# Skip product on TensorE diagonals, state decay in VectorE's addition, a later norm in the SSD loop, and weights loaded a stage earlier, in a two-layer hybrid backbone

**Profile.** How to read it: one execution, slowest core, us unless ns; L and a number is a source line. 1 busy time by engine, 2 the same in 40 slices (tenths; PEclk the granted TensorE clock), 3 DMA queues, 4 the chain that set the end, 5 groups by cost and what they waited for, 6 DMA issues and landing times.

```text
span 2870.1 us, 44383 instructions; the slowest of 8 cores (2842.8 to 2870.1 us)
## 1 busy us (share of the span) xinstructions
PE 2307.2 (80%) x15253; PEld 1248.5 (44%) x15432; DVE 1719.6 (60%) x3024; ACT 1228.1 (43%) x2408; POOL 594.4 (21%) x606
## 2 busy tenths in 40 slices
PE   2487666886678979999997966677657897999998
PEld 2364443433345435555543644443324443444444
DVE  1624764568665286666668457655867527666665
ACT  1434665667475131111124456674756713111112
POOL 1312121057530040000003122102746003000000
PEclk9798997876789999999998989888669998999999
...
DMA packets 103493, 144.88 MB, mean 50 GB/s; under 512 B 8296, under 2 KB 73192, under 8 KB 103280
## 3 DMA queue, kind: packets, MB, share of 16 engines
...
...
## 4 chain that ended last, share of the span: by engine, by line
PE 50%; DVE 16%; issue 11%; ACT 11%; DMA 6%; POOL 5%; POOLq 0%; DVEq 0%; ACTq 0%; SPq 0%
PE ps L984 15%; PE ps L952 15%; PE ps L917 6%; ACT W_PTa L1715 4%; DMA Y_wm<-w_mod 2%; PE ps L759 2%; PE ps L443 2%; POOL X_C L1787 1%; DVE Wz_syb L1215 1%; PE ps L405 1%; DVE Y_ntmp L1041 1%; PE ps L742 1%; DMA W_wx<-w_in 1%; DVE Wz_su L1286 1%; ACT X_mh L1584 1%
## 5 line engine op out<-in xcount | busy, mean ns | idle before, releaser
L952 PE MATMUL ps<-H_hT,Y_wu 128*128 128x512 bf16 (+1 forms) x2258 | 483.6, 370 | 16.0 <-POOL H_hT L1917 7.9
L984 PE MATMUL ps<-Y_hid,Y_wd 128*128 128x512 bf16 (+1 forms) x2258 | 480.8, 368 | 15.7 <-DVE X_xT L1410 11.7
L1740 ACT ACTIVATE Y_rl<-ps 128x512 f32<-128x512 f32 (+1 forms) x288 | 162.4, 573 | 685.3 <-PE ps L952 675.0
L1410 DVE SCALAR_TENSOR_TENSOR X_xT<-ps,C_modp,X_xT 128x512 f32<-128x512 f32 (+1 forms) x576 | 402.0, 718 | 43.4 <-PE ps L984 5.6
L1386 DVE TENSOR_TENSOR Y_hid<-Y_rl 128x512 bf16<-128x512 f32 (+1 forms) x288 | 195.5, 685 | 278.6 <-ACT Y_rl L1740 278.5
L952 PEld LDWEIGHTS ps<-H_hT,Y_wu 128*128 128x128 bf16 x2304 | 227.0, 99 | 262.7 <-issue 19.2
L984 PEld LDWEIGHTS ps<-Y_hid,Y_wd 128*128 128x128 bf16 x2304 | 224.6, 98 | 259.8 <-issue 19.2
L917 PE MATMUL ps<-Y_yT,H_wo 128*128 128x512 bf16 (+1 forms) x850 | 179.9, 372 | 3.3 <-DVEq L385 2.5
L1463 ACT ACTIVATE W_nsq<-X_xT 128x4096 bf16<-128x4096 f32 (+1 forms) x19 | 63.5, 3344 | 204.2 <-PE ps L405 126.1
L1715 ACT ACTIVATE W_PTa<-ps 128x1024 bf16<-128x1024 f32 x160 | 147.9, 1065 | 3.0 <-PE ps L891 2.7
L1927 POOL DMA_DIRECT2D Y_wu<-w_up x16 | 14.2, 889 | 605.4 <-PE ps L917 353.2
...
## 6 DMA issues: line engine op xcount, KB each, us to landing
...
```

What stands on the lines that cost most here:

```text
L952: mm = pe.matmul(ps[fc][:, 0:n], lhsT=wu[sl % 2][:, k, fc * 128:(fc + 1) * 128], rhs=hT[:, k, s0:s0 + n], start=k == 0, stop=k == 7)
L984: mm = pe.matmul(ps[4 + c % 4][:, 0:n], lhsT=wd[sl % 2][:, fc, c * 128:(c + 1) * 128], rhs=hid[step % 2][:, fc, 0:n], start=fc == 0, stop= ...
L1410: dve.scalar_tensor_tensor(out=xT[:, c, s0:s0 + n], in0=ps[4 + c % 4][:, 0:n], scalar=modp[l][:, 40 + c, j:j + 1], in1=xT[:, c, s0:s0 + n] ...
L1740: act.activation(out=rl[fc][:, 0:n], in_=ps[fc][:, 0:n], func=AF.Relu)._wait_ge(*at("f_up", l, step, fc)).then_inc(*sig("f_rl", l, step, fc))
```

**Old kernel.**

| | us |
|---|---|
| median of 3 runs | 2877.0 (2874.1 to 2992.3) |
| the profiled execution | 2872.1 |
| its span on the slowest core (2842.8 to 2870.1 over the eight) | 2870.1 |

**Task.**

```
xbc = silu(depthwise_conv(p['ssd_xbc'], conv_w, conv_b))      # -> xs, bm, cm
dt  = softplus(p['ssd_dt'] + dt_bias);  la = dt * a_head
# per chunk and direction:
w      = exp(a_end - acum) * dt
h_new  = exp(a_end) * h + einsum('bhs,bhsp,bhsn->bhpn', w, xc, bc)
scores = einsum('bhtn,bhsn->bhts', cc, bc) * seg * dt
y      = einsum('bhts,bhsp->bhtp', scores, xc) + exp(acum) * einsum('bhtn,bhpn->bhtp', cc, h)
# both directions added, then
y = (y + d_skip[:, None] * xs).reshape(bsz, n, SSD_WIDTH)
return rms_norm(y * silu(p['ssd_z']), norm_g)
```

**Patch.** It has six parts.

1. The product of x with D leaves GpSimd. VectorE once per layer makes diagonals of D, in a high part `dgh` and a low part `dgl` (`dve_s_diag`), and TensorE adds both times x to A in PSUM: 24 matmuls per step where there were 8.
2. The state's decay leaves GpSimd: VectorE multiplies by the decay and adds the product in one operation per head, four of 64 columns.
3. The SSD loop is put in another order. `sxw` goes to GpSimd; `su` of step s - 1 is made after both halves of PT, in front of y; the second sum of `sDT` of a step stands one step later on GpSimd; ScalarE makes the norm of step s - 2 at the head of step s, takes exponential 1 ahead of 0, and puts the output between the pairs. TensorE transposes the result of step s - 1 between the two halves of A.
4. `wx` is loaded in the mLSTM's loop and `wa` in the SSD's, with the areas laid out anew.
5. In the opening, x has eight buffers and is transposed first, with modulation groups after blocks 3, 5, 7 and 9; the norm product of tile i - 1 follows the copies of tile i. Modulation groups 4 to 11 move from the gate stage into the V loop, after blocks 3, 5, ... 17, with loads 6 to 11 issued in GpSimd's part of that loop, and `wg` and `mw0` are loaded later.
6. SyncE takes part in no meeting; it waits for the attention's end before it loads `xT` again.

```diff
+    MOD_AFTER = (3, 5, 7, 9)
...
-        for fg in range(4):
-            pe.wait_ge(*at(f"ld_wm0{fg}", fg))
...
+                if tb in MOD_AFTER:
+                    fg = MOD_AFTER.index(tb)
+                    pe.wait_ge(*at(f"ld_wm0{fg}", fg))
+                    if fg >= 2:
+                        pe.wait_ge(*at("mod_add", 0, fg - 2))
+                    pe_mod(pe, 0, fg, wm[fg], ps[6 + fg % 2])
...
+            if l == 0 and c % 2 == 1 and c > 1:
+
+                fg = 4 + (c - 3) // 2
+                pe.wait_ge(*at(f"ld_wm0{fg % 2}", fg))
+                pe_mod(pe, 0, fg, wm[fg % 2], ps[3][:, 8 * (fg - 4):8 * (fg - 3)])
...
             for g in range(2):
+                if g == 1 and s > 0:
+                    pe_s_out(pe, l, s - 1)
                 pe.wait_ge(*at("s_PT", l, s, g))
                 for h in range(4):
                     hh = g * 4 + h
...
+                    pe.matmul(ps[3][:, hh * 64:(hh + 1) * 64], lhsT=sPT[g][:, h * 128:(h + 1) * 128], rhs=x_, start=True, stop=False)
+                    pe.matmul(ps[3][:, hh * 64:(hh + 1) * 64], lhsT=dgh[:, hh, :], rhs=x_, start=False, stop=False)
+                    mm = pe.matmul(ps[3][:, hh * 64:(hh + 1) * 64], lhsT=low, rhs=x_, start=False, stop=True)
                 mm.then_inc(*sig("s_A", l, s, g))
...
+            dve.wait_ge(*at("s_hb", l, d, n - 1))
+            dve.wait_ge(*at("s_H", l, d, n - 1))
+            for h in range(4):
+                st = dve.scalar_tensor_tensor(out=H32[d][:, h * 64:(h + 1) * 64], in0=H32[d][:, h * 64:(h + 1) * 64], scalar=decS[:, c, d, h:h + 1], in1=ps[6][:, h * 64:(h + 1) * 64],
+                                              op0=ALU.mult, op1=ALU.add)
+            st.then_inc(*sig("s_H", l, d, n))
...
+    def dve_s_diag(dve, l):
+
+        dve.tensor_copy(out=dsp[:], in_=rv(RV_DSK, 8)).then_inc(*sig("s_d0", l))
+        dve.tensor_tensor(out=dlo[:], in0=rv(RV_DSK, 8), in1=dsp[:], op=ALU.subtract)._wait_ge(*at("s_d0", l)).then_inc(*sig("s_d1", l))
+        dve.tensor_tensor(out=dgh[:], in0=ident_b.unsqueeze(1).to_broadcast([128, 8, 128]), in1=dsp[:].unsqueeze(2).to_broadcast([128, 8, 128]), op=ALU.mult)
...
         for s in range(ns):
             n = s + off
...
+            if s >= 2:
+                act_s_rs(act, l, s - 2)
             if s > 0:
...
+                act_s_hb(act, l, 1, n - 1)
+            for i in (1, 0):
+                act_s_dt(act, l, s, i)
             if s >= 2:
                 act_s_y(act, l, s - 2)
...
+            for i in (2, 3):
+                act_s_dt(act, l, s, i)
...
+            if l == 0 and n % 2 == 1 and 3 <= n < 15:
+                pool_mod(pool, 6 + (n - 3) // 2)
...
+            if rev[n] == 6:
+
+                pool.wait_ge(*at("m_N", l, s, 0))
+                pool.dma_start(out=wx[:], in_=win_v[l][:, :, OFF_XBC:OFF_XBC + 768]).then_inc(*dma("ld_wx", l))
...
+            if s > 0:
...
+                if n < NB - 1:
+                    pool_s_xw(pool, l, n, rev[n])
+                pool_s_da(pool, l, s - 1, 1)
+            pool_s_da(pool, l, s, 0)
+            if rev[n] == 4:
+
+                pool.wait_ge(*at("s_yz", l, s - 2))
+                pool.dma_start(out=wa[:], in_=win_v[l][:, :, OFF_AQ:OFF_AQ + 768]).then_inc(*dma("ld_wa", l))
...
-            if tb >= 4:
-                sp.wait_ge(*at("x_tr", tb - 4, 1))
-            sp.dma_start(out=xin[tb % 4][:], in_=src).then_inc(*dma(f"ld_x{tb % 4}", tb))
+            if 8 <= tb < 12:
+                sp.wait_ge(*at("mod_mm", 0, (tb - 8) // 2))
+            elif tb >= 4:
+                sp.wait_ge(*at("x_tr", tb - 8 if tb >= 12 else tb - 4, 1))
+            sp.dma_start(out=xin[x_buf(tb)][:], in_=src).then_inc(*dma(f"ld_x{x_buf(tb)}", tb))
```

More of the change, by code:

```diff
@@ L255, in build, with x_buf @@
     wm = [RY.place(f"wm{i}", [128, 8, 512], BF16, o_) for i, o_ in enumerate((0, 8192, 32768, 40960))]
-    xin = [RY.place(f"xin{i}", [128, D], F32, 16384 + 4096 * i) for i in range(4)]
+    xin = [RY.place(f"xin{i}", [128, D], F32, 16384 + 4096 * i) for i in range(4)] + [RY.place(f"xin{i + 4}", [128, D], F32, 4096 * i) for i in range(4)]
+    def x_buf(tb):
+        return tb % 4 if tb < 8 else (tb - 4) % 8
     RW.cur = 0
@@ L314, in build @@
     RX.cur = gate_mark
-    wx = RW.take("wx", [128, 8, 768], BF16)
+    wx = RX.place("wx", [128, 8, 768], BF16, gate_mark + 5216)
+    RW.cur = 12288
     wz = RW.take("wz", [128, 8, 512], BF16)
@@ L344, in build @@
     RX.cur = 0
-    qk = RX.take("qk", [128, 6, NT], BF16)
     va = RX.take("va", [128, NB, 2, 66], BF16)
@@ L385, in meet @@
         e.drain().then_inc(*sig("meet_" + me, stage))
-        for other in ENGINES:
+        for other in COMPUTE:
             if other != me:
@@ L1892, in gpsimd @@
             if l == 0:
-                for fg in range(6, 12):
-                    pool.wait_ge(*at("mod_mm", 0, fg - 2))
-                    pool.dma_start(out=wm[fg % 2][:], in_=wmod_v[0][:, :, fg * 512:(fg + 1) * 512]).then_inc(*dma(f"ld_wm0{fg % 2}", fg))
+                pool_mod(pool, 4)
+                pool_mod(pool, 5)
             meet(pool, "pool", ("gates", l))
```

231 lines of the change are left out of this document (107 added, 124 removed).

**Estimate beforehand.** It saw TensorE filling the MLPs and projections, DMA limiting the opening, VectorE fullest in the SSD loop. Terms -18 -23 +8 -16 -22 +3 -23 = -91 from 2872.1 give 2781, plus 3: 2784 us, range 2748 to 2815.

**After the run.** Change in run time: -2.5%.

The changed kernel takes 2803.9 us against 2875.6 of the kernel before, measured beside each other: a ratio of 0.9754 (95% interval 0.9729 to 0.9780), 71.6 us less. The forecast was 2784 (range 2748 to 2815), so the sign and the range held, and 20 us of the forecast gain of 91 are missing. A slow execution, in which the cores of one die show a lower granted clock, is in both medians (2992.3 us before, 3025.9 after) and is left out of every ratio. The span of the profiled execution went from 2870.1 to 2798.8 us. The eight cores also lie closer together: 2783.7 to 2798.8, where they were 2842.8 to 2870.1.

What follows compares the result with a forecast made beforehand.

Steps and rivals of the forecast that it cites:

- The opening, -18: Start to the first gates: x transposed first, fourth weight load at 57, one VectorE stall saved; 115 us instead of 133.
- The gates of layer 0, -23: Gate stage of layer 0: without modulation groups it takes as long as layer 1's, 38.6 instead of 61.8 us.
- The V loop, +8: V loop of layer 0: eight modulation groups stretch step pairs by 4 us, late weight loads add about 4.
- `wx` -16, `wa` -22: Heads of SSD and attention, both layers: earlier loads remove waits, 16 us for `wx`, 11 per layer for `wa`.
- The forward scan, +3: Forward scan: four-operation decay hidden on VectorE; diagonal products cost 1.5 us visible per layer.
- The SSD loop, -23: SSD loop, both layers: a step falls from 7.34 to 6.65 us over 33 steps, bounds 0 to minus 44.
- The gates of layer 1, 0: Gate stage of layer 1: no change forecast, 0 us.
- the opening and the V loop gain less: Rival: opening only minus 8, V loop plus 14, with DMA at 0.93; 2800 us, chance 0.1.
- The serial norm: Rival: the norm makes the SSD loop serial, a step 11.5 us, 2946 us in all; slower given chance 0.04.
- a late `wa`: Rival: `wa` comes late because its issue waits for yz, at most 11 us per layer, 2806; chance 0.01.

Runs made afterwards that it cites:

- experiment 8: Changed kernel, new opening order kept, with SyncE asking for x blocks 10 to 17 only after the fourth modulation group; 2785.8 us, ratio 0.9687.
- experiment 2: Changed kernel with the opening order and four x buffers of before, `wg`, `mw0` and modulation loads 4 and 5 still late; 2790.1 us, ratio 0.9716.
- experiment 3: Changed kernel with four modulation buffers instead of two in the V loop of layer 0; 2785.8 us, ratio 0.9698.
- experiment 4: Changed kernel with the loads of `wx` and `wa` put back to the heads of the SSD and attention stages; 2828.3 us, ratio 0.9852.
- experiment 5: Changed kernel without the skip product in A (8 matmuls per step instead of 24); ratio 0.9771, beside 0.9824 for the changed kernel on that chip.
- experiment 7: Changed kernel with the transposes of step s - 1's result behind both halves of A; ratio 0.9791, beside 0.9824 for the changed kernel.
- experiment 6: Changed kernel with GpSimd's `sxw` moved behind the second sum of `sDT` in each SSD step; 2788.4 us, ratio 0.9718 beside 0.9824.

**Why the prediction was right, and where it was not.**

The forecast gain was 17.6 us too large by the table. The misses add up to 32.9 us, and 15.3 of gain that the forecast did not have, or had too small, stand against them. Without these the time would have been 2819, outside the range: that it held is in part luck.

**The opening, -18: failed.** It is the step with the largest miss, 16.6 us. The failing piece is "the fourth weight load lands between 52 and 62; I take 57": it landed at 68. The sum of the volumes was not what failed; the order in which they are served was taken for granted. With the x blocks behind block 9 held back (experiment 8) the load lands at 52 and the gates start at 115. The second piece, that the new order of the norm saves a stall, failed by less: from the first norm product to the gates it is 61.6 us, where I took 56 and it was 59.8 before and 59.8 in experiment 2. In that stretch of the changed kernel the DMA share is 0.56, and in experiment 8, at 0.99, the stretch has the same length, 61.0. So behind 70 us not the DMA bounds it; that the chain of copies, squares and exponentials does is my reading of the waits.

**The gates of layer 0, -23: right** (-22.5). Layer 1's stage was the right measure.

**The V loop, +8: mis-sized** (+13.9, the upper bound). The waits for loads are 10.7 us where I took 4, in four places, the longest of 5.5 for group 6. Its buffer is free when group 4 ends at 184.3, GpSimd issues the load at 187.2, and TensorE has it at 199.3: 15 us in all, where I took 12.5. Experiment 3 shows that the waits are nearly all of it; the groups' own part (4 in the forecast) is 1.1.

**`wx` -16, `wa` -22: right in size** on the slowest core (-16.4; the waits for `wa` were 11.4 and 11.6 and are gone). Two things beside them were missed: TensorE stood still ahead of the convolution part and ran it at the lower mean clock (-7.5 without the wait on the slowest core; experiment 4 brings it back), and a load beside a loop costs something there (0.10 us per SSD step).

**The forward scan, +3:** +1.2. The four operations take 0.84 us together in the rows, 0.87 in the forecast.

**The SSD loop, -23:** -27.6, steps of 6.57 and 6.69 where I took 6.65 for both. The number was nearly right and part of its reason was not, so that much of it is luck. Layer 0 came out at the forecast's 6.65 by its own count (6.64); most of the rest is layer 1, whose step was 7.58 before and was taken as 7.34. TensorE's 16 matmuls were charged half to the path, and leaving them out gave nothing back (experiment 5), and the norm between the halves of A, taken as the next bound, is none (experiment 7). VectorE is: it is busy 110.7 of 126.9 us, and it holds the loop because y2 and yz stand still for GpSimd. "VectorE's 5.7" per step left that stretch of yz out, though the prediction named it under what would be wrong; experiment 6 shows that it costs 0.63 to 0.69 us of each step. A's rows lie 0.03 us apart, and so do the weight loads that go with them:

```profile
641.61 0.19 PE L827 MATMUL ps<-Y_xtok,Wx_sPT 128*128 128x64 bf16 x1 [2.10 <-DVE Wx_sPT L1262]
641.63 0.19 PE L828 MATMUL ps<-Y_xtok,Wx_dgh 128*128 128x64 bf16 x1
641.66 0.19 PE L829 MATMUL ps<-Y_xtok,X_dgl 128*128 128x64 bf16 x1
...
641.61 0.10 PEld L828 LDWEIGHTS ps<-Y_xtok,Wx_dgh 128*128 128x128 bf16 x1
641.63 0.10 PEld L829 LDWEIGHTS ps<-Y_xtok,X_dgl 128*128 128x128 bf16 x1
```

The Trainium skill (TensorE: Matmul & The Clock Gate, "LDWEIGHTS (loading the stationary operand)") gives a load columns / 1.2 ns, 107 for these 128, and the prediction weighed what one load behind the other would cost. This case's trace agrees with the length of a load, 0.10, and shows that they do not stand one behind the other: the next begins 0.03 us later.

**The gates of layer 1, 0: missed** (+6.6 on this core, 0 to 2.2 on the other seven). The stage's own rows of the changed kernel:

```profile
1532.55 2.96 PE L459 MATMUL ps<-H_hT,W_mw 128*128 128x256 bf16 x19
1539.66 10.25 PE L459 MATMUL ps<-H_hT,W_mw 128*128 128x256 bf16 x77 [4.15 <-issue]
```

TensorE stops in the middle of a product, three matmuls into a unit of sixteen, and waits for nothing that the profile names. The other traces tell more. In the twelve runs other than the kernel before and experiment 5, TensorE stops here on 24 of the 96 cores, for 1.2 to 4.2 us, always ahead of the same matmul, the 164th of the stage. The profile's DMA packets include those that carry instructions (queue q8). On each of the 24 such a packet ends 6.0 us or more into the stage, and TensorE goes on 1.2 to 1.6 us behind its end; on the 72 others it ends by 5.2 us, and there is no such stop. So TensorE's own instructions came late, and only on some cores. Why the packet is late there, with `mw1` on its way or by something else, stays open, and no run was made for it. Experiment 4 has no such stop on any core, without its edit touching this stage, so this loss is luck of the execution.

**The rivals.** What happened is nearest to "the opening and the V loop gain less", 2800, to which I gave 0.1; its mechanism (DMA at 0.93) was the right one for the fourth load of the opening. In the V loop it was the two buffers (experiment 3). The serial norm did not come, nor a late `wa`.
